# Down projection by column halves in a mixture-of-experts block, and one check around its later rounds

**Trace summary.** The page is one execution under the profiler, slowest core; times in us unless marked ns, Lnnn a source line. Parts: engine busy times, 40 slices in busy tenths (PEclk is TensorE's granted clock), DMA queues, the critical chain, the costliest instruction groups (busy, mean ns, idle before and its releaser), DMA issues.

```text
span 1174.1 us, 13641 instructions
## 1 busy us (share of the span) xinstructions
PE 1116.0 (95%) x5144; PEld 510.5 (43%) x5144; DVE 305.0 (26%) x550; ACT 206.8 (18%) x352; POOL 36.1 (3%) x44
## 2 busy tenths in 40 slices
PE   6999999999999999999999898989898989898986
PEld 6867788744343434343433332324242424242423
DVE  5566766511211202111112111111111111111111
ACT  5646565411010101000010000000000000000000
POOL 1005310000000000000000000000000000000000
PEclk9999999989999999999999999999999999999999
DMA  9654238889999999999999999999999999999995
GB/s 370 224 192 142 73 108 334 347 323 422 389 421 419 421 421 421 422 422 421 422 422 423 422 422 421 423 421 422 422 422 422 422 422 422 422 421 422 422 422 208
DMA packets 61613, 438.55 MB, mean 374 GB/s; under 512 B 6864, under 2 KB 6992, under 8 KB 9456
## 3 DMA queue, kind: packets, MB, share of 16 engines
q1 hardware_dynamic: 60768, 433.56, 90.3%
q10 hardware_dynamic: 816, 4.59, 1.0%
HBM read 437.08 MB, written 1.05 MB: 373 GB/s over the span
## 4 chain that ended last, share of the span: by engine, by line
PE 45%; SPq 38%; DMA 12%; issue 3%; ACT 1%; DVE 1%; ACTq 0%; DVEq 0%
SPq L237 37%; PE bank L712 13%; PE bank L406 12%; DMA ring<-in_expert_w 11%; PE bank L724 8%; PE bank L678 2%; PE bank L389 2%; PE bank L755 2%; PE bank L631 2%; PE bank L462 1%; PE bank L498 1%; PE bank L473 1%; SPq L292 1%; DMA gate_r<-in_attn_norm 0%; PE bank L753 0%
## 5 line engine op out<-in xcount | busy, mean ns | idle before, releaser
L712 PE MATMUL bank<-ring,feat_r 128*64 128x512 f32 x1504 | 336.3, 596 | 8.6 <-DMA ring<-in_expert_w 8.6
L712 PEld LDWEIGHTS bank<-ring,feat_r 128*64 128x64 f32 x1504 | 102.5, 137 | 232.7 <-issue 200.3
L724 PE MATMUL bank<-ring,soft_r 128*64 128x512 f32 x768 | 177.4, 599 | 15.3 <-DMA ring<-in_expert_w 15.3
L1326 DVE TENSOR_SCALAR gate_r<-bank 128x512 f32<-128x512 f32 x32 | 22.1, 692 | 463.0 <-PE bank L712 463.0
L406 PE MATMUL bank<-ring_s,feat_s 128*128 128x512 f32 (+2 forms) x448 | 135.7, 385 | 2.5 <-DVE ring_s L1080 2.3
L724 PEld LDWEIGHTS bank<-ring,soft_r 128*64 128x64 f32 x768 | 50.8, 136 | 123.4 <-issue 86.8
L1026 ACT ACTIVATE gate_r<-gate_r 128x512 f32<-128x512 f32 x32 | 20.1, 630 | 387.9 <-DVE gate_r L1326 387.9
L406 PEld LDWEIGHTS bank<-ring_s,feat_s 128*128 128x128 f32 x448 | 80.4, 188 | 17.7 <-issue 5.2
L406 PE MATMUL bank<-ring_s 128*128 128x512 f32 (+2 forms) x224 | 84.3, 376 | 0.0
L1342 DVE COPY soft_r<-bank 128x512 f32<-128x512 f32 x16 | 11.1, 692 | 269.1 <-PE bank L724 269.1
L1080 DVE TENSOR_TENSOR ring_s<-ring,ring_s 128x1024 fp32r<-128x1024 f32 (+2 forms) x56 | 67.1, 1230 | 25.3 <-ACT ring_s L793 25.2
(11 more groups left out here) (205 smaller groups left out, 763.1 us busy)
## 6 DMA issues: line engine op xcount, KB each, us to landing
ring<-in_expert_w SPq DMA_DIRECT2D x284, 1024.0 KB, 26.2
latT_r<-in_expert_w SPq DMA_DIRECT2D x24, 1024.0 KB, 27.1
qka_r<-in_expert_w SPq DMA_DIRECT2D x24, 1024.0 KB, 27.4
v_r<-in_expert_w SPq DMA_DIRECT2D x24, 1024.0 KB, 27.7
lat_r<-in_expert_w SPq DMA_DIRECT2D x24, 1024.0 KB, 29.6
ring<-in_head_w SPq DMA_DIRECT2D x23, 1024.0 KB, 4.8
ring<-in_head_w SPq DMA_DIRECT2D x7, 768.0 KB, 8.1
gate_r<-in_expert_w ACTq DMA_DIRECT2D x2, 1024.0 KB, 6.3
```

The lines of the kernel that those rows point to most:

```text
L712: mm = pe.matmul(b[e * SLOTS:(e + 1) * SLOTS, :], xT[:, k, e * SLOTS:(e + 1) * SLOTS], w[:, e, g, :], start=False, stop=(k == KD - 1), ski ...
L724: mm = pe.matmul(bank[4 + h][e * SLOTS:(e + 1) * SLOTS, :], aT[k // 4][:, k % 4, e * SLOTS:(e + 1) * SLOTS], w[:, e, h, :], start=(k == 0) ...
L1326: ts(glu[:, f], bank[2 * f][:], LIMIT, None, ALU.min).then_inc(sem(f"glu_ready{f}"), 1)
```

**Starting point.**

| what | value |
| --- | --- |
| median of 3 runs | 1176.91 us (1176.73 to 1178.52) |
| the profiled execution, its own time | 1176.03 us |
| its span in the trace | 1174.1 us |
| TensorE matmul busy | 1116.0 us (95%) |
| VectorE busy, ScalarE busy | 305.0 us (26%), 206.8 us (18%) |
| moved by DMA | 438.55 MB, mean 374 GB/s |
| chain that ended last | PE 45%, SyncE's queue 38%, DMA 12% |

**Task.**

```python
logits = (t @ w_router).astype(jnp.float32) + b_router.astype(jnp.float32)
top_val, top_idx = lax.top_k(logits, TOP_K)
top_w = jax.nn.softmax(top_val, axis=-1)
gates = jnp.einsum('nk,nke->ne', top_w, jax.nn.one_hot(top_idx, N_EXPERTS, dtype=jnp.float32)).astype(h.dtype)
for e in range(N_EXPERTS):
    u = t @ w1[e] + b1[e]
    glu = jnp.minimum(u[:, :D_EXPERT], SWIGLU_LIMIT)
    lin = jnp.clip(u[:, D_EXPERT:], -SWIGLU_LIMIT, SWIGLU_LIMIT)
    a = glu * jax.nn.sigmoid(SWIGLU_ALPHA * glu) * (lin + 1.0)
    out = out + gates[:, e:e + 1] * (a @ w2[e] + b2[e])
```

**Change tried.** The down weights are laid out so that the first four chunks hold the first 512 output columns and the last four the others. The first half is copied out after the fourth chunk and scattered after the sixth. The gather of the next pair moves ahead of the third chunk, into banks 0 and 1, and the bias matmuls that open the next pair run between the eighth chunk and the second scatter. The last pair stands outside the loops on TensorE and ScalarE and does without a gather for a pair that does not follow. On every engine one check stands around the three later rounds, and SyncE loads the count ahead of the stores of the output.

```diff
@@ sync
+            sp.wait_ge(sem("counted"), 1)
+            most = sp.value_load(fullest_i[0:1, 0:1], min_val=0, max_val=SEQ)
             for i in range(2 * NM):
                 m, c = i % 2, slice((i // 2) * HALF, (i // 2 + 1) * HALF)
                 sp.wait_ge(sem("acc_added"), 4 * (PAIRS - 1) + i + 1)
                 sp.dma_start(out[m * P:(m + 1) * P, c], acc[:, m, c]).then_inc(sem("stored"), 16)
             sp.wait_ge(sem("stored"), 16 * 2 * NM)
-            sp.wait_ge(sem("counted"), 1)
-            most = sp.value_load(fullest_i[0:1, 0:1], min_val=0, max_val=SEQ)
-            with sp.Fori(1, ROUNDS) as r:
-                with sp.If(most > r * SLOTS):
+            with sp.If(most > SLOTS):
+                with sp.Fori(1, ROUNDS) as r:
+                    with sp.If(most > r * SLOTS):
...
@@ tensor
-            def gather():
+            def gather(b0):
...
-                        mm = pe.matmul(bank[6 + k // 4][:, (k % 4) * P:(k % 4 + 1) * P], t_sb[:, m, k * P:(k + 1) * P],
+                        mm = pe.matmul(bank[b0 + k // 4][:, (k % 4) * P:(k % 4 + 1) * P], t_sb[:, m, k * P:(k + 1) * P],
...
+            def scatter(h, j, second):
+
+                pe.wait_ge(sem(f"y_copied{h}"), j + 1)
+                for m in range(NM):
+                    if second:
+                        pe.matmul(bank[2 * h + m][:], weightT[:, m * P:(m + 1) * P], b2_sb[:, h * HALF:(h + 1) * HALF],
+                                  start=True, stop=False, skip_group_check=True)
+                    pe.matmul(bank[2 * h + m][:], gatedT[:, m * P:(m + 1) * P], y_sb[:, h * HALF:(h + 1) * HALF],
+                              start=not second, stop=True, skip_group_check=True).then_inc(sem("scattered"), 1)
...
-                for k in range(KD):
-                    if k % 4 == 0:
-                        pe.wait_ge(sem(f"aT_copied{k // 4}"), j + 1)
-                    w = pair_arrive(i, cycle, 2 * KD + k).rearrange("p (e h n) -> p e h n", e=2, h=2)
-                    for h in range(2):
+
+                for c in range(KD):
+                    h = c // 4
+                    if h == 0 and c % 2 == 0:
+                        pe.wait_ge(sem(f"aT_copied{c // 2}"), j + 1)
+                    w = pair_arrive(i, cycle, 2 * KD + c).rearrange("p (q e n) -> p q e n", q=2, e=2)
+                    for q in range(2):
+                        k = 2 * (c % 4) + q
                         for e in range(2):
...
-                    if k == 2:
+                    if c == 1:
                         pe.wait_ge(sem("act_ready1"), j + 1)
                         turn_act(1)
...
-                    if k == 3:
-
-                        pe.wait_ge(sem("aT_copied1"), j + 1)
-                        pe.wait_ge(sem("onehot_ready"), j + 2)
-                        gather()
-                pe.wait_ge(sem("gatedT_copied"), j + 1)
+                        if ahead:
+                            pe.wait_ge(sem("onehot_ready"), j + 2)
+                            gather(0)
+                    if c == 5:
+                        pe.wait_ge(sem("gatedT_copied"), j + 1)
+                        if ahead:
+                            pe.wait_ge(sem("xT_copied"), 2 * j + 4)
+                        if first:
+                            pe.wait_ge(sem("weightT_copied"), 1)
+                        scatter(0, j, second)
+
+                if ahead:
+                    pe.wait_ge(sem("acc_added"), 4 * j + 2)
+                    start_u(0, j + 1)
...
+                scatter(1, j, second)
...
-            with pe.Fori(1, PAIRS // 2) as j:
+            last = PAIRS // 2 - 1
+            with pe.Fori(1, last) as j:
                 pair(0, j)
                 pair(1, j)
+            pair(0, last)
+            pair(1, last, ahead=False)
...
@@ vector
-                dve.wait_ge(ring_used, JOB_CHUNKS * j + NHEAD + JOB_CHUNKS)
-                dve.tensor_copy(y_sb[:, HALF:], bank[5][:]).then_inc(sem("y_copied1"), 1)
-                for i in range(2 * NM):
-                    h, m = i // 2, i % 2
-                    dve.wait_ge(sem("scattered"), 4 * j + i + 1)
-                    a = acc[:, m, h * HALF:(h + 1) * HALF]
-                    tt(a, bank[i][:], a, ALU.add).then_inc(sem("acc_added"), 1)
+                for h in range(2):
+                    if h == 1:
+                        dve.wait_ge(ring_used, JOB_CHUNKS * j + NHEAD + JOB_CHUNKS)
+                        dve.tensor_copy(y_sb[:, HALF:], bank[5][:]).then_inc(sem("y_copied1"), 1)
+                    for m in range(NM):
+                        dve.wait_ge(sem("scattered"), 4 * j + 2 * h + m + 1)
+                        a = acc[:, m, h * HALF:(h + 1) * HALF]
+                        tt(a, bank[2 * h + m][:], a, ALU.add).then_inc(sem("acc_added"), 1)
...
@@ expert_weights
-    down = w2.reshape(PAIRS, 2, KD, P, D).transpose(0, 2, 3, 1, 4).reshape(PAIRS, KD, P, SLOT)
+    down = w2.reshape(PAIRS, 2, KD // 2, 2, P, 2, HALF).transpose(0, 5, 2, 4, 3, 1, 6).reshape(PAIRS, KD, P, SLOT)
```

More of the change, by code:

```diff
@@ L323, in _ @@
             sp.wait_ge(sem("stored"), 16 * 2 * NM)
-            sp.wait_ge(sem("counted"), 1)
-            most = sp.value_load(fullest_i[0:1, 0:1], min_val=0, max_val=SEQ)
-            with sp.Fori(1, ROUNDS) as r:
-                with sp.If(most > r * SLOTS):
[L328 to L336, removed]
+            with sp.If(most > SLOTS):
+                with sp.Fori(1, ROUNDS) as r:
+                    with sp.If(most > r * SLOTS):
+                        with sp.Fori(0, PAIRS // 2) as j:
+                            for i in range(2):
+                                load_pair(i, 2 * j + i, r * (PAIRS // 2) + j)
+                        sp.wait_ge(sem("rounds_added"), r)
+                        for m in range(NM):
+                            sp.dma_start(out[m * P:(m + 1) * P, :], acc[:, m]).then_inc(sem("stored"), 16)
+                        sp.wait_ge(sem("stored"), 16 * 2 * NM + 16 * NM * r)
+                        sp.sem_inc(sem("rounds_stored"), 1)
         @block.gpsimd
@@ L685, in pair_arrive @@
                 if isinstance(cycle, int):
-                    n = NHEAD + i * JOB_CHUNKS + c
+                    n = NHEAD + (2 * cycle + i) * JOB_CHUNKS + c
                     pe.wait_ge(landed[slot_of(n)], 16 * lap_of(n))
@@ L696, in turn_act, with pair @@
                 mm.then_inc(sem(f"act_turned{half}"), 1)
-            def pair(i, cycle, first=False, second=False):
-                j = 2 * cycle + i
+            def scatter(h, j, second):
[6 more added lines that the diff above has]
+                              start=not second, stop=True, skip_group_check=True).then_inc(sem("scattered"), 1)
+            def pair(i, cycle, first=False, second=False, ahead=True):
+                j = 2 * cycle + i
+                if not ahead and not isinstance(cycle, int):
+                    pe.wait_ge(sem("onehot_ready"), j + 1)
+                    pe.wait_ge(sem("aT_copied1"), j)
+                    gather(6)
+                    pe.wait_ge(sem("acc_added"), 4 * j - 2)
+                    start_u(0, j)
                 for f in range(2):
-                    if not (first and f == 0):
+                    if f == 1:
                         if not first:
-                            pe.wait_ge(sem("acc_added"), 4 * j - 2 + 2 * f)
-                        start_u(f, j)
+                            pe.wait_ge(sem("acc_added"), 4 * j)
+                        start_u(1, j)
                     for k in range(KD):
@@ L717, in pair @@
                             turn_act(0)
-                for k in range(KD):
-                    if k % 4 == 0:
-                        pe.wait_ge(sem(f"aT_copied{k // 4}"), j + 1)
-                    w = pair_arrive(i, cycle, 2 * KD + k).rearrange("p (e h n) -> p e h n", e=2, h=2)
-                    for h in range(2):
+                for c in range(KD):
[5 more added lines that the diff above has]
+                        k = 2 * (c % 4) + q
                         for e in range(2):
                             mm = pe.matmul(bank[4 + h][e * SLOTS:(e + 1) * SLOTS, :],
-                                           aT[k // 4][:, k % 4, e * SLOTS:(e + 1) * SLOTS], w[:, e, h, :],
+                                           aT[k // 4][:, k % 4, e * SLOTS:(e + 1) * SLOTS], w[:, q, e, :],
                                            start=(k == 0), stop=(k == KD - 1), skip_group_check=True)
-                        if k == KD - 1 and h == 0:
-                            mm.then_inc(sem("y_half"), 1)
                     mm.then_inc(ring_used, 1)
-                    if k == 2:
+                    if c == 1:
                         pe.wait_ge(sem("act_ready1"), j + 1)
@@ L746, in pair @@
+                if ahead:
+                    pe.wait_ge(sem("acc_added"), 4 * j + 2)
+                    start_u(0, j + 1)
                 if first:
-                    pe.wait_ge(sem("weightT_copied"), 1)
                     pe.wait_ge(sem("counted"), 1)
```

(46 more changed lines are left out.)

**Predicted.** Weight transfers were taken to set the time in the rounds, with gains only at the end: 1176.9 - 1.5 (last addition) - 3.0 (close) + 0.2 (extra matmul switch) = 1172.6 us; expected 1172.5 us, range 1169.3 to 1175.3.

**Effect.** The edit hardly moved the run time (-0.19%).

The changed kernel took 1175.68 us (median of 20 runs, 1173.47 to 1178.52) against 1177.72 us before (20 runs, 1176.24 to 1181.18). The ratio is 0.9981, 95% interval 0.9973 to 0.9988: faster by about 2.2 us, half of what was forecast and above the forecast range. The profiled span is 1173.8 us (before 1174.1).

What follows compares the result with a forecast made beforehand.

Steps and rivals of the forecast that it cites:

- the transfers set the time in the rounds: Rounds of expert pairs from 460 us: weights run at 422 GB/s, a chunk every 2.49 us; TensorE needs 1.76 us and waits.
- The strongest way to a slower kernel: Split scatter opens a pause in every pair; TensorE falls behind, some 4 us over the rounds, ending near 1180 us; slower 0.05.
- keeps their sum: First two pairs, where TensorE holds transfers back: gather and scatter move, their sum stays; up to 0.2 us lost to another switch.
- the last addition comes 1.5 us sooner: Last pair: without the unused gather and with the scatter split, the last addition ends near 1164.3 us, not 1165.8.
- half of the 6 us behind the last addition: After the last addition: earlier register load and one check for three loop turns save a guessed 3 us of 6.0.

**Why the prediction was wrong: the end gained what was forecast, the stream lost half of it.**

The main cause of the measured outcome: the end of the kernel gained about 4.6 us, as forecast, but the weight stream, which sets the time, arrived 2.6 us later, where the forecast had 0.2. Of this 1.7 us come from the scatter that now runs ahead of the last two chunks in the first two pairs, 0.7 us come with the code of the peeled pair, and 0.2 us stay unexplained. Of the 3.1 us between 1172.6 us forecast and 1175.7 measured, another 0.8 us are the kernel before itself, which the forecast took at 1176.9 us from three runs and which took 1177.7 in the 20 beside the change.

With the new end alone (register load ahead of the stores, one check) the kernel took 1176.16 us, 0.9976 of the time before (0.9963 to 0.9989); the whole change took 0.9981 (0.9973 to 0.9988), and 0.9992 (0.9978 to 1.0005) when it was timed once more. So the gain that is left is no more than that part alone brings. The reordered pair and the peeled pair together bring nothing that the times can show.

- **That the transfers set the time in the rounds, and that no pause opens there: right.** 422 GB/s before and after from 460 us on. The strongest way to a slower kernel, a pause in every pair, did not occur.
- **That in the first two pairs the change "keeps their sum" and costs up to 0.2 us: this is the step that failed.** The sum was kept: from the first pair's first up matmul to that of the second TensorE took 55.15 us before and after. But there TensorE's release of slots feeds the stream, and not the sum but the moments of release count. With half the scatter ahead of the seventh chunk the last two slots of the first pair come free 1.7 us later, counted from the first up matmul (49.7 and 51.4 us, before 48.0 and 49.7). TensorE's chain there (start, duration, what), before and after:

```profile
284.60 7.02 PE bank L724 x32
291.62 3.63 PE bank L755 x8
...
282.48 7.02 PE bank L744 x32
289.49 1.92 PE bank L706 x4
291.41 3.58 PE bank L744 x16
```

Before, the last four down chunks (x32) run without a break and the scatter (x8) follows; after, half of the scatter (L706 x4) stands ahead of the last two chunks (x16). In the four traces with the split scatter (the change twice, the change with the gather back after the fourth chunk, the change without the peeled pair) the chunks were 1.2 to 1.7 us late near 348 us; in the other three without it -0.3 to 0.15 us against the kernel before. Moving the gather back alone left 1.2 us; putting the whole scatter back at the end of the pair left 0.15 us with the gather early and -0.28 with it late. Two places of the scatter against two of the gather thus show which part does it. Why the stream loses this much and not less while its transfers wait for slots was not shown.
- **That the last addition comes 1.5 us sooner: right as a distance from the last chunk, not as a moment.** From the last chunk's landing it took 7.42 us before and 6.09 us after, 1.3 us. Leaving out the useless gather gives 1.1 of it; the split scatter 0.25. The forecast's own terms add up to an end near 1164.0 us, 1.8 us sooner; 1164.3 was put down. The moment itself came 2.9 us later than before (1168.7 us), as the chunks did; 1.65 us of this arose ahead of all that the change touches.
- **That half of the 6 us behind the last addition, 3 us, goes: a guess that hit (3.25 us), in part by luck.** The load and the later turns of the loop, which it named, make 2.5 us. The other 0.7 us were not in the sum: with the scatter split, the first half of the output is stored earlier, and the last stores are through 2.3 us after the last addition in place of 3.0. With the new end alone only 1.6 us were saved, for there one store took 1.47 us to issue and the last wait for stores was 2.5 us in place of 1.8.
- **Not in the sum: the code of the peeled pair.** Three transfers of instructions, 0.05 MB in all, run among the weights between 1066 and 1126 us, and from 1130 us on the chunks are 0.7 us later; the kernels without a peeled pair have neither there. The view of the DMA queues of the change, 1055 to 1160 us (packets, MB, share):

```profile
q8 instruction: 3, 0.05, 0.2%
```

TensorE's matmuls there (start, duration, what, idle before and releaser), where a chunk is due every 2.49 us:

```profile
1126.04 3.65 PE L729 MATMUL bank<-ring,feat_r 128*64 128x512 f32 x16
1130.42 1.94 PE L729 MATMUL bank<-ring,feat_r 128*64 128x512 f32 x8 [0.73 <-DMA ring<-in_expert_w]
1132.92 1.94 PE L729 MATMUL bank<-ring,feat_r 128*64 128x512 f32 x8 [0.56 <-DMA ring<-in_expert_w]
```

The chunk of 1130.4 us landed 3.2 us after the one ahead of it, and every later one kept the 0.7 us. In four of the five traces with a peeled pair the step is 0.7 to 1.4 us, in the fifth (gather and scatter both at their old places) it is absent, and in the three without a peeled pair it never occurs. The transfers are of 16 KB each. The Trainium skill, "Runtime: NRT & Kernel Launch", section "Instruction fetch mechanics", says that an engine's instructions are refilled by DMA in blocks of 16 KiB; the trace agrees, 0.05 MB in three. Only the slowest of a chunk's 16 parts counts: the parts of one landed within 2.1 us of each other before, 3.1 us after the change and 3.8 us behind that transfer. The Trainium skill, "DMA: Bandwidth & Descriptors", section "Why a DMA increments its semaphore by 16 and not by 1", says that the engines of one transfer finish independently and that only the full count means that all has landed; the spread of 2.1 to 3.8 us agrees.

- **Not in the sum either: a lower clock behind the second pair.** Two of the four traces with the split scatter show the granted clock at 0.74 and 0.76 from 350 to 360 us and lost 1.8 us there; none of the four without it does. Over the timed runs for which a clock is known, a mean granted clock of 0.991 or less occurred in 11 of 56 with the split scatter and in 1 of 94 without. All 11 had the gather early too (11 of 44; 0 of 12 with the split scatter and the gather late), so it may take both; that is not shown. In the 20 runs of the change the 7 with such a clock took 1176.9 to 1178.5 us and the other 13 took 1173.5 to 1176.3. So it bears on the median, though the first trace of the change does not show it.

Each kernel has one trace (the change two), and the intervals of the times are some 2 to 3 us wide; the single terms rest on the traces, and none of them is shown by the times.

**What to carry to other kernels.**

Where a ring of slots feeds the engine that limits a stretch, moving work inside that stretch is not free because its sum is kept: look at when each slot comes free while the transfers wait for slots. Peeling a loop's last turn added code that had to be fetched among the saturated weights, so price it against the work that it leaves out. When a change has an end of its own, run that end alone: here it gave as much as the whole change, within the intervals.

**What the runs showed of the hardware that was not expected.**

- One 16 KB transfer of instructions can delay a saturated stream of weights for good, by 0.7 to 1.4 us, while two of the three in the same trace of the change left no mark. That the third fell on the part of the chunks that was already the latest is a reading of the spread (3.1 to 3.8 us), not shown by itself.
- Skipping the body of one untaken check cost SyncE 2.5 us (1169.8 to 1172.4 us) the first time and some 0.7 us for each further turn; with one check the first cost remains. The last wait for stores is 0.7 us shorter when the four stores are issued over 7.7 us (the change) and not over 3.7 us (the new end alone).
- The median time of one and the same kernel moved by 1.5 us between two sets of runs (1175.68 and 1177.20 us), along with its mean granted clock (0.9936 and 0.9928).
